# First mixer: projections of x times its norm weight, with the root mean square applied to their results

**Profile.** One profiled execution on the slowest core, in us unless ns is written; L12 is line 12 of the kernel. 1 busy time (PEld: TensorE's weight loads), 2 busy tenths in 40 slices (PEclk: granted clock), 3 DMA queues, 4 the chain that ended last, 5 costly groups with the idle time before them and its releaser, 6 DMA issues.

```text
span 1566.9 us, 17613 instructions; the slowest of 8 cores (1559.6 to 1566.9 us)
## 1 busy us (share of the span) xinstructions
PE 1380.6 (88%) x6721; PEld 1022.5 (65%) x6721; DVE 926.6 (59%) x1381; ACT 441.8 (28%) x935; POOL 742.9 (47%) x462
## 2 busy tenths in 40 slices
PE   4999999999999999999999999998898877654565
PEld 2877886876777888888878778885666675310000
DVE  5899865724769999992255226472333442666443
ACT  3211553223221221211022134413334332233222
POOL 2655337742656767776656354333433331134331
PEclk9999999999999999999999999998999989856555
DMA  7222113221222333333322342112153633599998
GB/s 205 86 90 83 66 56 113 94 82 41 81 67 95 97 104 96 94 95 94 98 91 81 114 142 68 54 54 81 42 174 108 209 127 133 179 334 345 329 345 279
DMA packets 47171, 200.78 MB, mean 128 GB/s; under 512 B 4720, under 2 KB 6000, under 8 KB 38896
## 3 DMA queue, kind: packets, MB, share of 16 engines
q1 hardware_dynamic: 36448, 129.71, 25.7%
q0 software_dynamic: 9216, 67.11, 12.6%
q10 hardware_dynamic: 1424, 2.85, 0.7%
HBM read 199.39 MB, written 0.26 MB: 127 GB/s over the span
## 4 chain that ended last, share of the span: by engine, by line
PE 54%; DVE 20%; DMA 11%; issue 7%; ACT 4%; POOL 2%; DVEq 0%; ACTq 0%; POOLq 0%
DMA sb_ring<-in_experts,sb_expert 10%; PE banks L1641 10%; PE banks L1643 9%; PE banks L1642 9%; DVE sb_sq L2356 7%; PE banks L703 3%; PE banks L905 3%; PE banks L897 3%; DVE sb_tmp L2366 3%; PE banks L1690 2%; DVE sb_sq L2354 2%; POOL sb_wL L1618 1%; DVE sb_zL L599 1%; PE banks L1787 1%; PE banks L440 1%
## 5 line engine op out<-in xcount | busy, mean ns | idle before, releaser
L1618 POOL TENSOR_TENSOR sb_wL<-sb_raw,sb_wH 128x1024 fp32r<-128x1024 f32 x159 | 386.5, 2431 | 404.5 <-PE banks L1643 374.7
L1641 PE MATMUL banks<-sb_hH,sb_wH 128*128 128x512 f32 x696 | 280.0, 402 | 7.3 <-DVE sb_hL L599 3.2
L1643 PE MATMUL banks<-sb_hH,sb_wL 128*128 128x512 f32 x696 | 273.9, 393 | 0.0
L1642 PE MATMUL banks<-sb_hL,sb_wH 128*128 128x512 f32 x696 | 273.6, 393 | 0.0
L1613 POOL TENSOR_SCALAR sb_wH<-sb_raw 128x1024 fp32r<-128x1024 f32 x159 | 202.0, 1270 | 54.7 <-DMA sb_raw<-in_weights 54.7
L1048 PE MATMUL banks<-sb_ring,sb_pick 128*64 128x512 f32 x256 | 112.3, 991 | 81.7 <-ACT sb_pick L1234 81.7
L1641 PEld LDWEIGHTS banks<-sb_hH,sb_wH 128*128 128x128 f32 x696 | 132.1, 190 | 42.2 <-issue 5.4
L1643 PEld LDWEIGHTS banks<-sb_hH,sb_wL 128*128 128x128 f32 x696 | 132.0, 190 | 28.3
L1642 PEld LDWEIGHTS banks<-sb_hL,sb_wH 128*128 128x128 f32 x696 | 132.2, 190 | 27.4 <-issue 1.4
L1629 POOL DMA_INDIRECT sb_ring<-in_experts,sb_expert x64 | 66.4, 1037 | 175.6 <-PE banks L1048 113.4
L2356 DVE SCALAR_TENSOR_TENSOR sb_sq<-sb_uab,sb_params,sb_sq 128x512 f32<-128x512 f32 x88 | 147.4, 1676 | 3.1
(11 more groups left out here) (457 smaller groups left out, 2526.3 us busy)
## 6 DMA issues: line engine op xcount, KB each, us to landing
sb_raw<-in_weights SPq DMA_DIRECT2D x207, 512.0 KB, 3.6
sb_tA<-in_weights SPq DMA_DIRECT2D x4, 2048.0 KB, 13.1
sb_tB<-in_weights SPq DMA_DIRECT2D x2, 2048.0 KB, 26.8
sb_tC<-in_weights SPq DMA_DIRECT2D x2, 2048.0 KB, 12.7
sb_xT<-in_xT SPq DMA_DIRECT2D x2, 512.0 KB, 8.5
sb_xT<-in_xT ACTq DMA_DIRECT2D x2, 512.0 KB, 9.7
sb_memT<-in_memT SPq DMA_DIRECT2D x1, 1024.0 KB, 25.6
sb_ring<-in_experts,sb_expert POOLq DMA_INDIRECT x64, 19.8
```

The lines of the kernel that those rows point to most:

```text
L1618: nc.gpsimd.tensor_tensor(wL[:, n % LOS, :], raw[:, t % RAWS, :], wH[:, n % HIS, :].bitcast(F32), ALU.subtract).then_inc(sems("weights_lo" ...
L1641: pe.matmul(out, hi, H, start=start, stop=False)
L1642: pe.matmul(out, hi, L, start=False, stop=False)
L1643: return pe.matmul(out, lo, H, start=False, stop=stop)
```

**Starting point.**

| what | value |
|---|---|
| three timed runs, median | 1573.27 us (1569.41 to 1710.02) |
| profiled execution: own time, span of its slowest core | 1568.65 us, 1566.9 us |
| busy over the span: PE, DVE, POOL, ACT | 88%, 59%, 47%, 28% |
| 0 to 26 us: PE busy, DMA rate | 4.09 us, 259 GB/s |
| 26 to 38 us: PE busy, DVE busy, granted TensorE clock | 11.24 us, 11.66 us, 0.88 |
| 38 to 82 us: PE busy, DVE busy | 44.00 us, 36.37 us |
| 82 to 129 us: PE busy, DVE busy | 46.94 us, 45.61 us |
| 129 to 160 us: PE busy, DVE busy | 28.94 us, 29.66 us |
| 160 to 215 us: PE busy, DVE busy | 54.46 us, 44.76 us |

**Reference program.**

```python
def rmsnorm(x, g):
    xf = x.astype(jnp.float32)
    y = xf * lax.rsqrt(jnp.mean(xf * xf, axis=-1, keepdims=True) + EPS)
    return (y * g.astype(jnp.float32)).astype(x.dtype)

def hybrid_mixer(h, positions, ...):          # h = rmsnorm(x, norm_mix_g)
    proj = jnp.einsum("bsd,dc->bsc", h, w_in)  # 1024 -> 512 q, 512 k, 512 v, 1024 u
    q, k = partial_rope(q, positions), partial_rope(k, positions)
    a = diff_attention(q, k, v, lam)           # causal, 4 heads
    u = u[..., :512] * sigmoid(u[..., 512:])   # gate, then a causal convolution of 31 taps
...
```

**Change tried.** hH and hL are now the parts of x times the norm weight alone: ScalarE writes the high part as soon as a block of x is there, VectorE the low part. The squares follow, and their sums and the spreading of the inverse root are put beside the second u tile. The inverse root of each token is applied later: to both halves of u as VectorE reads them out of PSUM (scaled_u, before the sigmoid), to cosine and sine for q and k, and as ScalarE's scale for v. The gate is then a product of two operands in SBUF. Of the constants only the first 256 columns (of 1921) are loaded ahead of the weights, the rest behind the third weight tile; the parameters are now the first load of ScalarE's queue. The sums of the memory's squares sit two tiles later. Left out of the diff below are places where only the count of a wait on few_in grows by 16, and one wait of the taps that is now on u_gated.

```diff
--- before.py
+++ after.py
@@ -1573,9 +1573,10 @@
             x_blocks = a["xT"].rearrange("(n k p) t -> n p k t", p=P, k=2)
             sp.dma_start(xT[:, 0:2, :], x_blocks[0]).then_inc(sems("x_in0"), 16)
             sp.dma_start(xT[:, 4:6, :], x_blocks[2]).then_inc(sems("x_in2"), 16)
-            sp.dma_start(cst[:], a["consts"]).then_inc(sems("consts_in"), 16)
+            sp.dma_start(cst[:, 0:2 * P], a["consts"][:, 0:2 * P]).then_inc(sems("consts_in"), 16)
             for t in range(N_TILES):
-                if first and t == RAWS:
+                if t == RAWS:
+                    sp.dma_start(cst[:, 2 * P:N_CONST], a["consts"][:, 2 * P:N_CONST]).then_inc(sems("few_in"), 16)
                     sp.dma_start(B["memT"][:], a["memT"].rearrange("(k p) t -> p k t", p=P)).then_inc(sems("mem_in"), 16)
                 if t >= RAWS:
                     past = t - RAWS
@@ -1695,28 +1696,29 @@
 
             if first:
 
-                E.made("norm")
-                E.n["made sq"] = KB
-                pe.wait_ge(sems("sq_used"), KB)
-                for t in range(TB):
-                    mm = pe.matmul(ps[2][:, t:t + 1], dg[:, 0, t * P:(t + 1) * P], ones[:, 0:1], start=(t == 0), stop=True,
-                                   skip_group_check=True)
-                mm.then_inc(sems("both_sums"), 1)
-                spread_pe(E)
-
-                def memory_norm(b, k):
-
-                    if k == 6:
-                        for g in (2 * b, 2 * b + 1) if b < 4 else ():
+                def token_sums():
+
+                    E.made("norm")
+                    E.n["made sq"] = KB
+                    pe.wait_ge(sems("sq_used"), KB)
+                    for t in range(TB):
+                        mm = pe.matmul(ps[2][:, t:t + 1], dg[:, 0, t * P:(t + 1) * P], ones[:, 0:1], start=(t == 0), stop=True,
+                                       skip_group_check=True)
+                    mm.then_inc(sems("both_sums"), 1)
+
+                def beside_u(b, k):
+
+                    if b == 0:
+                        E.wait("gain_ready")
+                    elif b == 3 and k == 0:
+                        E.at("rb_used", 1)
+                    if b == 1 and k in (0, 6):
+                        token_sums() if k == 0 else spread_pe(E)
+                    elif k == 6:
+                        for g in (2 * b - 4, 2 * b - 3) if 2 <= b < 6 else ():
                             sum_block(E, g == 0, nt=MB)
-                        if b == 6:
+                        if b == 7:
                             spread_pe(E, NMEM)
-
-                def beside_u(b, k):
-
-                    if b == 0:
-                        parts_ready(k)
-                    memory_norm(b, k)
 
 
                 for b in range(8):
@@ -1726,6 +1728,7 @@
                     emptied(E, TILE["in_qk"] + b)
                     if b == 0:
                         emptied(E, TILE["in_u"] + 7)
+                        pe.wait_ge(sems("few_in"), 16 * 4)
                     E.at("roped", b - 1)
                     nc.tensor.matmul(ps[3 + b % 2][:, :], C("swap"), B["qkT"][:, b, :], start=True,
                                      stop=True).then_inc(sems("swapped"), 1)
@@ -1933,9 +1936,9 @@
         def _(eng):
             E = side(eng, "act")
             x_blocks = a["xT"].rearrange("(n k p) t -> n p k t", p=P, k=2)
+            eng.dma_start(par[:], a["params"][:, 0:N_KEPT]).then_inc(sems("consts_in"), 16)
             eng.dma_start(xT[:, 2:4, :], x_blocks[1]).then_inc(sems("x_in1"), 16)
             eng.dma_start(xT[:, 6:8, :], x_blocks[3]).then_inc(sems("x_in3"), 16)
-            eng.dma_start(par[:], a["params"][:, 0:N_KEPT]).then_inc(sems("consts_in"), 16)
             eng.dma_start(B["attT"][:, 1, 0:256], a["params"][:, N_KEPT:N_PARAM]).then_inc(sems("few_in"), 16)
             eng.dma_start(B["pos"][:], a["pos"].partition_broadcast(P)).then_inc(sems("few_in"), 16)
             eng.dma_start(B["seen"][:], a["seen"]).then_inc(sems("few_in"), 16)
@@ -1950,12 +1953,13 @@
             if first:
 
                 act.preload_act_table(ACT.Sqrt)
+                eng.wait_ge(sems("consts_in"), 32)
                 for k in range(KB):
                     eng.wait_ge(sems(f"x_in{k // 2}"), 16)
+                    act.activation(hH[:, k, :], xT[:, k, :], ACT.Copy, scale=PM("norm_mix", k)).then_inc(sems("gain_hi"), 1)
+                for k in range(KB):
                     square(E, xT[:, k, :], ready="sq_early")
                 root_act(E, TB)
-                for k in range(KB):
-                    hi_part(E, hH[:, k, :])
                 eng.wait_ge(sems("mem_in"), 16)
                 for k in range(4):
                     square(E, B["memT"][:, k, :], NMEM)
@@ -1965,11 +1969,10 @@
                 E.wait("lam_sums", 2)
                 act.activation(sc[:, 2:4], sc[:, 0:2], ACT.Exp).then_inc(sems("lam_exp"), 1)
                 for b in range(4):
-                    if b == 2:
+                    if b == 3:
                         root_act(E, MB)
-                    t = TILE["in_u"] + 2 * b + 1
-                    tile_ready(E, t)
-                    empties(act.activation(tmp[:, b, :], bank(t), ACT.Sigmoid), t)
+                    emptied(E, TILE["in_u"] + 2 * b + 1)
+                    act.activation(tmp[:, b, :], tmp[:, b, :], ACT.Sigmoid).then_inc(sems("u_sigmoid"), 1)
                     for k in range(4, 8) if b == 0 else ():
                         square(E, B["memT"][:, k, :], NMEM)
                 for k in range(KB):
@@ -1981,7 +1984,7 @@
                 tile_ready(E, TILE["in_v"] + 3)
                 act.preload_act_table(ACT.Exp)
                 for t in (1, 2, 3, 0):
-                    act.activation(B["vtok"][:, t, :], ps[V_BANK[t]][:, :], ACT.Copy).then_inc(sems("vtok"), 1)
+                    act.activation(B["vtok"][:, t, :], ps[V_BANK[t]][:, :], ACT.Copy, scale=st[:, 0, 44 + t:45 + t]).then_inc(sems("vtok"), 1)
                 E.arrive()
                 E.eng.wait_ge(sems("dve_idle"), E.phase)
                 units = [(h, i) for h in range(4) for i in range(TB)]
@@ -2145,20 +2148,24 @@
             if first:
 
                 chain(v.memset(B["cpad"][:, :, 0:TAPS - 1], 0.0))
+                eng.wait_ge(sems("consts_in"), 32)
+                for k in range(KB):
+                    gained_lo(E, "norm_mix", hH, hL, k)
                 for k in range(KB):
                     add_square(E, k)
-                eng.wait_ge(sems("consts_in"), 32)
                 chain(v.tensor_scalar(sc[:, 4:5], PM("subln"), 1.0 - 0.2, None, ALU.mult))
                 E.wait("both_sums")
-                norm_dve(E, chain, **NORMS["mix"])
+                root_dve(E, chain, 1, KB, 1.0 / D)
+                chain(v.tensor_copy(st[:, 0, 44:44 + TB], small(3, TB)))
+                diagonal(E, 0)
 
                 lams = B["attT"][:, 1, :]
-                eng.wait_ge(sems("few_in"), 16 * 3)
+                eng.wait_ge(sems("few_in"), 16 * 4)
                 for n in range(2):
                     chain(v.tensor_tensor(lams[:, 256 + 64 * n:320 + 64 * n], lams[:, 128 * n:128 * n + 64], lams[:, 128 * n + 64:128 * n + 128], ALU.mult))
                     v.tensor_reduce(sc[:, n:n + 1], lams[:, 256 + 64 * n:320 + 64 * n], AX, ALU.add).then_inc(sems("lam_sums"), 1)
                 ang, y = B["att"][:, 0, :], B["att"][:, 1, :]
-                eng.wait_ge(sems("few_in"), 16 * 3)
+                eng.wait_ge(sems("few_in"), 16 * 4)
                 chain(v.tensor_copy(B["attT"][:, 0, :], B["pos"][:]))
                 chain(v.tensor_scalar(ang, B["attT"][:, 0, :], C("invfreq"), None, ALU.mult))
                 magic = 1.5 * 2.0 ** 23
@@ -2170,12 +2177,21 @@
                     chain(v.scalar_tensor_tensor(out=ang, in0=y, scalar=-c, in1=ang, op0=ALU.mult, op1=ALU.add))
                 v.tensor_scalar(ang, ang, 3.1415925, -3.1415925, ALU.min, ALU.max).then_inc(sems("angles"), 1)
 
+                rows = B["oT"][:, 3, :]
+
+                def scaled_u(b):
+
+                    t = TILE["in_u"] + 2 * b
+                    tile_ready(E, t + 1)
+                    empties(v.tensor_tensor(tmp[:, b, :], bank(t + 1), rows, ALU.mult), t + 1)
+                    empties(v.tensor_tensor(B["cpad"][:, b, TAPS - 1:TAPS - 1 + S], bank(t), rows, ALU.mult), t)
+
                 def gate(b):
 
-                    t = TILE["in_u"] + 2 * b
-                    tile_ready(E, t)
-                    emptied(E, t + 1)
-                    empties(v.tensor_tensor(B["cpad"][:, b, TAPS - 1:TAPS - 1 + S], bank(t), tmp[:, b, :], ALU.mult), t)
+                    c = B["cpad"][:, b, TAPS - 1:TAPS - 1 + S]
+                    E.wait("u_sigmoid")
+                    emptied(E, TILE["in_u"] + 2 * b)
+                    v.tensor_tensor(c, c, tmp[:, b, :], ALU.mult).then_inc(sems("u_gated"), 1)
 
 
                 units = [(h, i) for h in range(4) for i in range(TB)]
@@ -2214,22 +2230,33 @@
                 SPLIT = 4 * TAPS - BESIDE
```

(46 more changed lines are left out.)

**After the run.** New time over old: 1.0099, so slower.

The changed kernel takes 1585.87 us (median of 9 runs), the kernel before 1570.92 us (10 runs on the same chips); the ratio is 1.0099, with a 95% interval of 1.0087 to 1.0111. Some of the 19 runs are slow ones, with a lower granted clock on one die; the ratio leaves them out, and without them the medians are 1585.82 and 1569.85 us. The prediction was 1575 us with a range of 1565 to 1583: the time went the way of its sum, but by 15 to 16 us instead of 4.

The account below looks back on a forecast made before the run. TensorE and VectorE were taken to share the bound where the change acts; TensorE gains 10 us, but VectorE's list grows by 2.8 + 2.3 + 0.7 - 1.8 = 4 us, delaying attention to 159 us: 1575 us, range 1565 to 1583.

Parts of the forecast that it names:

- its sum: VectorE's list up to attention: 2.8 + 2.3 + 0.7 - 1.8 = 4 us more, so attention starts near 159 us.
- the sign: Whole kernel: slower, since VectorE's added work delays attention by 4 us; within 2% was given 0.96.
- The first product near 19 us: TensorE's start: x needs only a copy and a subtraction, 0.85 MB of constants leave the queue; 7 us earlier than 25.86.
- The lead reaches the fourth u tile, near 46.5 us instead of 57: TensorE's u tiles: earlier first product plus some 4 us in the first tile, then 6.39 us per tile.
- The first tap stays near 47.5: VectorE's first tap, at 47.7 before, now behind the fourth u tile and scaled_u(1), yet hardly moved.
- VectorE's added work less a wait that goes, 4 us: Behind the first tap: PSUM products 2.8, cosine and sine 2.3, gates 0.7, less the 1.75 us wait before 68.86.
- TensorE's lead turns into waits for banks and rotated blocks: TensorE before attention: its lead of 10 us is spent waiting.
- Everything behind shifts by what attention shifts: From attention's start on: all shifts by 4 us or a little less.
- The way to end far slower, by the lower clock through half of the q, k and v tiles (1604 us): TensorE, waiting inside six of twelve tiles, takes 5 us more each; slower by over 2% had chance 0.02.
- The way to end faster, VectorE keeping up (1567 us): Before attention: VectorE keeps up and half of TensorE's 10 us stays; faster by over 2% had chance 0.02.

**Why the prediction had the direction and missed the size.**

**Main cause.** The kernel became 15 to 16 us slower because attention starts 16.6 us later (170.3 us against 153.8, mean of the eight cores), and all behind it takes the same time: over seven kernels the median time less the start of attention is 1414.1 to 1415.8 us. The 16.6 us have three parts.

- 6.6 us come from the place of one call: scaled_u(1) stands ahead of the first tap in VectorE's list and waits 8.70 us for the fourth u tile (core 1). With the taps put first, the kernel took 1579.3 us instead of 1585.9, and with the same wait put into the kernel before, and nothing else, that kernel went from 1569.6 to 1576.9.
- 7.2 us come from the scaling of u, cosine and sine and the two-step gates: with the scaling left out (and so with the taps first) attention started at 156.5 us instead of 163.7, and the time was 1572.2 us.
- The last 2.7 us (156.5 against 153.8) remain with that scaling gone, and nearly all of them stand in VectorE's wait for the sixth u tile, which it gates at 69.95 us instead of 67.48. That tile is late because the fourth ends 0.6 us later on the mean and because the sums of the memory's squares, moved by two tiles, now lengthen the fifth and the sixth from 5.45 to 6.39 us each. This part is read from the traces; no run tried it alone.

On the slowest cores 11.08 of the 16.95 us stand ahead of the first tap, where the forecast had nothing, and 5.87 behind it, where it had 4. So the sign was forecast for a reason that held, and two thirds of the delay came from a step that the forecast had wrong.

Step by step:

- **The first product near 19 us: right.** It came at 19.76 instead of 25.86, and the first tile ended at 27.6 instead of 37.7, a lead of 10 us as forecast.
- **The lead reaches the fourth u tile, near 46.5 us instead of 57: wrong, and this is the step that failed.** The forecast gave each tile behind the first 6.39 us and put the wait for the token sums, which the change sets at the head of the second tile, at nothing. Their input was not there: TensorE, which takes the entries of its list in order, stood 5.93 us until 33.55 us, the sums took 1.84 us, and the second tile then ran 6 us at the lower of the two clocks, 1.2 GHz (0.43 us from one product to the next, 0.23 at 2.4 GHz). The fourth tile ended near 57.3, where it had been. With the sums put one tile later, and nothing else, the stand was 0.38 to 3.60 us, the first tap came at 51.7 us instead of 57.7 (mean of the cores) and attention at 164.0 instead of 170.3 on six of the eight cores; the time of that kernel scattered too much for a verdict.
- **Why the squares came late.** Before, ScalarE squared as soon as x was there, from 8.17 us on. In the changed kernel it waits for the constants' semaphore until 12.39 us, then makes the high parts of eight blocks, and squares four blocks from 17.31 and the other four only from 25.90, when VectorE's first sum has freed their buffers; VectorE first makes the eight low parts, which takes until 24.4, and adds the squares until 33.4. Before, the eight squares were added by 15.2.
- **The first tap stays near 47.5: wrong by 11 us** (58.76), as the consequence of that step. The forecast had seen that the tap would stand behind the fourth tile, and took the tile's time from the lead. With the taps freed from that wait the tap came at 48.4 and the kernel took 1579.3 us.
- **VectorE's added work less a wait that goes, 4 us: undersized.** From the first tap to attention it took 113.3 us (172.08 - 58.76) instead of 107.45 (155.13 - 47.68), so 5.9. The wait of 1.75 us for the sixth tile went, as forecast, and the four products out of PSUM took 0.68 or 0.69 us each, as forecast; cosine and sine took 3.5 us, not 2.3 (0.69 + 2.77), and the second gate, with both operands in SBUF, took 1.97 us instead of 0.68, where the forecast had 0.7 for all gates.
- **TensorE's lead turns into waits for banks and rotated blocks: partly right.** TensorE idles 10.07 us between 60 and 113 us, where it had idled 0.06, and the waits are for VectorE's diagonal (3.92) and for a bank that ScalarE empties late (6.15). TensorE had no lead left then; it waits because VectorE is late.
- **Everything behind shifts by what attention shifts: right**, 16.95 us against 16.9 us of span.
- **The way to end far slower, by the lower clock through half of the q, k and v tiles (1604 us): did not happen.** Between 113 and 152 us the granted clock was 1.00; it was 0.87 between 60 and 113, where TensorE waited anyway.
- **The way to end faster, VectorE keeping up (1567 us): not even without the scaling.** With the first product at the early time and the scaling of u, cosine and sine left out, the kernel took 1572.2 us, the one before 1569.5 on the same chip.

So the stand of 5.93 us was paid twice, as the wait and as the slow products behind it: they came 0.23 us apart ahead of the stand and 0.43 us apart behind it, until 41.4 us. The trace agrees here with the Trainium skill, TensorE: Matmul & The Clock Gate, section "Part 1: The HAM clock gate", which says that the throttled rate is the default state and activity lifts it.

**What to carry to other kernels.**

An operation that is moved into the shadow of another engine's work needs its input there at that time: ask first when its producer is done, for an in-order engine stands still in front of it and loses its lead, and here its clock too. Before a call that waits for another engine is put into the list of an engine without slack, put all work that does not need it ahead of it; one call moved behind five taps and the cosine work was worth 6.6 us. And where the start of a phase is set by one engine's list, work that another engine saves bought nothing here (1572.2 us with the early start and without the scaling, 1569.5 before), and what is added to the list is paid, except ahead of a point where that engine waits anyway. At such a point the other engine sets the time: the sixth tile, 2.5 us later through work moved beside it and the tile before, held VectorE up.

**What the runs showed of the hardware.**

VectorE's operations with two inputs in SBUF took up to about 2 us longer where they met GpSimd's. Most of the sums of the eight squares are one form; this is that line in the kernel before, where GpSimd was idle (duration ns min/median/max, first and last start):

```profile
L397 DVE TENSOR_TENSOR sb_dg<-sb_dg,sb_sq x6: 691/692/692, 10.2 to 14.5; 128x512 f32<-128x512 f32 x6
```

And the two such lines in the changed kernel, where GpSimd was splitting weights (low parts made, then squares added):

```profile
L424 DVE SCALAR_TENSOR_TENSOR sb_hL<-sb_xT,sb_params,sb_hH x8: 746/1134/2850, 13.3 to 21.6; 128x512 fp32r<-128x512 f32 x8
```

```profile
L397 DVE TENSOR_TENSOR sb_dg<-sb_dg,sb_sq x6: 691/692/2642, 26.0 to 31.9; 128x512 f32<-128x512 f32 x6
```

The sum of 2.64 us began at 28.36, while GpSimd's subtraction ran from 27.77 to 30.45, and ended at 31.0: 0.56 us behind it, a little less than its own length. The product for sine, 2.77 us, began at 64.54 inside a subtraction of GpSimd from 64.06 to 66.76. Scaling out of PSUM did not suffer: the eight of those took 0.68 or 0.69 us each, also the two from 57.55 us, beside a subtraction from 57.67 to 60.08. So a phase that has GpSimd busy is the wrong place for such work: the eight low parts took 11.16 us, 1.4 each on the mean, with 0.75 the shortest.

The Trainium skill, SBUF — State Buffer, section "🔬 SBUF: two separate sides", calls the port pair of VectorE and GpSimd an exclusive lock, held for the whole instruction, which a VectorE operation with two SBUF inputs needs against a GpSimd operation that reads SBUF. The ends of the two operations above agree with it.

Also unexpected: in one execution of the kernel with the token sums one tile later, cores 6 and 7 had a granted clock of 0.81 during 60 us of unbroken work behind two waits of 3.92 and 5.42 us, while core 2 with waits of 3.92 and 6.28 us was back at 1.00, and the other two cores of their die, 4 and 5, had 0.96 and 0.99. What holds it there no run here shows.
